# Splitting each expert dot in two, with half of the token operand in PSUM

## The edit

The token operand of the dots is 1024 wide. Its first half is copied into PSUM bank 3, its second half into a smaller `hn` in SBUF. Each dot becomes two of 512 with a result each; `whole_dots` adds the two results once per head, and the GELU reads the sum. Bank 3 is made free for this: key scores, turned picks and turned coefficients move into bank 2, which the queries now use with 256 columns; so a query waits for the scores of the head before it and for the picks and coefficients to have been read, where the key scores alone waited for these before.

```diff
 def slots():
-                u_at[r0 + S] = take("u", UR, ("dots_done", r0 + S + 1))
+                u_at[r0 + S] = take("u", UR, ("dots_done", 2 * (r0 + S + 1)))
...
-        hn = sb("hn", [P, D])
+        hn = sb("hn", [P, BW])
...
-        dots = sb("dots", [P, 2, TOPK])
+        dots = sb("dots", [P, 2, 2, TOPK])
+        whole = sb("whole", [P, 2, TOPK])
...
 def query(j, part):
                 w.wait_ge("qT_copied", queries_asked(j))
+                if part == 0:
+                    w.wait_ge("sc_copied", j)
...
-                        m = mm(bank(2, 2 * P * half, 2 * P * half + P * both), src[:, a, half * P:(half + 1) * P],
+                        m = mm(bank(2, P * both * half, P * both * (half + 1)), src[:, a, half * P:(half + 1) * P],
...
 def key_scores(j):
-                    m = mm(bank(3, k * P, (k + 1) * P), q, keys[:, 2 * h + k, :])
+                    m = mm(bank(2, k * P, (k + 1) * P), q, keys[:, 2 * h + k, :])
...
 def peer(l, S):                                # TensorE
                     if k in (8, 9) and asks((j + LEAD) // PH):
+                        w.wait_ge("it_done", j // 2 + 1)
+                        w.wait_ge("spread_done", j // 2)
                         query(j + LEAD, k - 8)
...
 def gelu(j):
-                w.wait_ge("dots_done", TOPK * (j + 1))
+                w.wait_ge("whole_done", j + 1)
                 w.wait_ge("coef_done", j)
-                nc.scalar.activation(gl[:], dots[:, j % 2, :], ACT.Gelu).then_inc(s["gelu_done"], 1)
+                nc.scalar.activation(gl[:], whole[:, j % 2, :], ACT.Gelu).then_inc(s["gelu_done"], 1)
...
 def tile_begins(n):
-                w.wait_ge("dots_done", P * n)
-                v.tensor_copy(hn[:], ps[:, 4 * BW:6 * BW]).then_inc(s["hn_done"], 1)
+                w.wait_ge("dots_done", 2 * P * n)
+                ch.inc(v.tensor_copy(bank(3), bank(4)))
+                v.tensor_copy(hn[:], bank(5)).then_inc(s["hn_done"], 1)
+                ch.wait()
...
 def dot(row):
-                v.tensor_tensor_reduce(u, u, hn[:], 1.0, 0.0, ALU.mult, ALU.add,
-                                       dots[:, j % 2, k:k + 1]).then_inc(s["dots_done"], 1)
+                v.tensor_tensor_reduce(u[:, 0:BW], u[:, 0:BW], bank(3), 1.0, 0.0, ALU.mult, ALU.add,
+                                       dots[:, j % 2, 0, k:k + 1]).then_inc(s["dots_done"], 1)
+                v.tensor_tensor_reduce(u[:, BW:D], u[:, BW:D], hn[:], 1.0, 0.0, ALU.mult, ALU.add,
+                                       dots[:, j % 2, 1, k:k + 1]).then_inc(s["dots_done"], 1)
+
+            def whole_dots(j):
+                w.wait_ge("dots_done", 2 * TOPK * (j + 1))
+                w.wait_ge("gelu_done", j - 1)
+                v.tensor_tensor(whole[:, j % 2, :], dots[:, j % 2, 0, :], dots[:, j % 2, 1, :], ALU.add).then_inc(s["whole_done"], 1)
...
 def peer(l, S):                                # VectorE
+                if k == 0 and 0 < i <= heads:
+                    whole_dots(j - 1)
```

More of the change, by code:

```diff
@@ L553, in hybrid_dit_peer @@
             "m_evac m_done mt_mm mT_done y_read var_m std_m x_mid ht_mm hT_done hn_done keys_in "
-            "qT_copied sc_mm sc_copied top_done exp_done idx_done gate_done it_mm it_done dots_done gelu_done "
+            "qT_copied sc_mm sc_copied top_done exp_done idx_done gate_done it_mm it_done dots_done whole_done gelu_done "
             "coef_done ct_mm spread_done v_used f_read var_e std_e x_new x_out v_chain a_chain").split()}
@@ L1141, in by_picks @@
                 for c in range(4):
-                    m = mm(bank(3, o, o + PAIR)[32 * c:32 * c + 32, :], src,
+                    m = mm(bank(2, o, o + PAIR)[32 * c:32 * c + 32, :], src,
                            ident[:].rearrange("p (i c) -> p c i", c=4)[:, c, :])
@@ L1440, in copy_qT @@
                 w.wait_ge("sc_mm", j)
-                got = bank(2).rearrange("p (a b) -> p a b", b=2 * P)
+                second = asked_with(n)
+                wide = P if second is None else 2 * P
+                got = bank(2, 0, 2 * wide).rearrange("p (a b) -> p a b", b=wide)
                 m = nc.scalar.copy(qT_sb[:], got[:, :, 0:P])
-                second = asked_with(n)
                 if second is not None:
@@ L1451, in copy_scores @@
                 w.wait_ge("top_done", j - 1)
-                nc.scalar.copy(flat(sc[j % 2]), bank(3, 0, 2 * P)).then_inc(s["sc_copied"], 1)
+                nc.scalar.copy(flat(sc[j % 2]), bank(2, 0, 2 * P)).then_inc(s["sc_copied"], 1)
             def exp_top(j):
@@ L1922, in turn_picks @@
                 w.wait_ge("v_used", PAIR * (pair - 2))
-                v.tensor_scalar(idxT[:, pair % 3, :], bank(3, 2 * P, 2 * P + PAIR), float(ORDER[pair // 4][0] * EXPERTS), None,
+                v.tensor_scalar(idxT[:, pair % 3, :], bank(2, 2 * P, 2 * P + PAIR), float(ORDER[pair // 4][0] * EXPERTS), None,
                                 ALU.add).then_inc(s["it_done"], 1)
@@ L1929, in spread_pair @@
                 w.wait_ge("v_used", PAIR * (pair - 1))
-                c4 = bank(3, 2 * P + PAIR, 2 * P + 2 * PAIR)
+                c4 = bank(2, 2 * P + PAIR, 2 * P + 2 * PAIR)
                 o = spread[:, pair % 2].rearrange("p i n -> p (i n)").rearrange("p (i n) -> p i n", n=32)
```

## The program it belongs to

```python
def blk(xb):                                             # 128 tokens
    q = (xb @ w_pq).reshape(PEER_BLOCK, PEER_HEADS, 2, half)
    s = jnp.einsum('thpd,hpnd->thpn', q, sub_keys)
    s1, i1 = lax.top_k(s[:, :, 0], PEER_TOPK)
    s2, i2 = lax.top_k(s[:, :, 1], PEER_TOPK)
    ...                                                  # the best 16 of 16 x 16 sums
    g = jax.nn.softmax(top, axis=-1)
    u = jnp.take(u_tab, expert, axis=0)
    v = jnp.take(v_tab, expert, axis=0)
    a = gelu(jnp.einsum('td,thkd->thk', xb, u)) * g
    return jnp.einsum('thk,thkd->td', a, v)
```

## The kernel as it stood

| | |
|---|---|
| median of three runs | 4708.84 us (4695.65 to 4709.34) |
| span of the profiled execution | 4811.2 us |
| the profiled execution's own time | not listed apart from its span |
| PE busy | 3263.2 us, 68% |
| DVE (VectorE) busy | 2772.9 us, 58%, 7116 instructions |
| ACT busy | 820.5 us, 17% |
| POOL busy | 2788.6 us, 58%, of which 2785 us are 2560 gathers |
| DMA | 1747.67 MB, mean 363 GB/s over the span |
| DMA, 600 to 3000 us | 372, 389, 401, 393 GB/s in four stretches of 600 us |
| DMA, 3800 to 4400 us | 385 GB/s |
| chain that ended last | PE 31%, POOL 24%, DMA 19%, issue 12%, DVE 7% |

### One profiled run, no edit

The page is one execution under the profiler, slowest core; times in us unless marked ns, Lnnn a source line. Parts: engine busy times, 40 slices in busy tenths (PEclk is TensorE's granted clock), DMA queues, the critical chain, the costliest instruction groups (busy, mean ns, idle before and its releaser), DMA issues.

```text
span 4811.2 us, 49686 instructions
## 1 busy us (share of the span) xinstructions
PE 3263.2 (68%) x17568; PEld 1676.2 (35%) x17568; DVE 2772.9 (58%) x7116; ACT 820.5 (17%) x1948; POOL 2788.6 (58%) x2575
## 2 busy tenths in 40 slices
PE   7778788987677976656754778668697745544333
PEld 4443345444354443322322433345343322221100
DVE  1136657556576567446765653286656666666652
ACT  1112122222012122101120120220311112010100
POOL 0004656456567666557777665035666676777775
PEclk9889888998798998867876889788898767766666
DMA  5759999899999999999999999379999999999998
GB/s 207 247 208 367 410 376 404 345 350 387 361 404 381 409 392 383 407 409 401 405 391 375 399 390 404 140 257 398 367 393 398 390 395 354 403 387 382 373 367 313
DMA packets 502166, 1747.67 MB, mean 363 GB/s; under 512 B 55072, under 2 KB 75808, under 8 KB 501664
## 3 DMA queue, kind: packets, MB, share of 16 engines
q0 software_dynamic: 368640, 1342.34, 72.0%
q1 hardware_dynamic: 115616, 389.05, 21.2%
q10 hardware_dynamic: 17664, 13.11, 0.8%
HBM read 1729.08 MB, written 15.20 MB: 363 GB/s over the span
## 4 chain that ended last, share of the span: by engine, by line
PE 31%; POOL 24%; DMA 19%; issue 12%; DVE 7%; another core or an unknown queue 3%; ACT 2%; SPq 0%; POOLq 0%; DVEq 0%; ACTq 0%
PE ps L827 30%; DMA vr<-in_v_tab,idxT 13%; POOL vr L800 12%; POOL ur L787 11%; DVE ur L1829 2%; DMA wring<-in_w_mod 2%; PE ps L830 1%; DMA wring<-in_w_gb 1%; DMA wring<-in_w_qkv 1%; DMA ur<-in_u_tab,idx 1%; DVE mx L1700 1%; DMA wring<-in_w_pq 1%; DMA wring<-in_w_out 0%; ACT arena L1276 0%
## 5 line engine op out<-in xcount | busy, mean ns | idle before, releaser
L1829 DVE CUSTOM_DVE_ANT_0 ur<-ur,hn 128x1024 f32<-128x1024 f32 x1280 | 1562.8, 1221 | 877.5 <-DMA ur<-in_u_tab,idx 753.2
L787 POOL DMA_INDIRECT ur<-in_u_tab,idx x1280 | 1372.4, 1072 | 1052.0 <-DVE idx L1912 462.6
L800 POOL DMA_INDIRECT vr<-in_v_tab,idxT x1256 | 1390.1, 1107 | 936.5 <-PE ps L827 521.2
L827 PE MATMUL ps<-vr,spread 128*32 128x512 f32 x5024 | 895.3, 826 | 870.6 <-DMA vr<-in_v_tab,idxT 778.7
L827 PE MATMUL ps<-wring,arena 128*128 128x512 f32 x2272 | 1067.1, 619 | 106.0 <-DMA wring<-in_w_qkv 36.6
L827 PEld LDWEIGHTS ps<-wring,arena 128*128 128x128 f32 x2272 | 431.2, 197 | 674.3 <-issue 601.2
L827 PEld LDWEIGHTS ps<-vr,spread 128*32 128x32 f32 x5024 | 181.6, 134 | 1362.5 <-issue 1360.6
L827 PE MATMUL ps<-hT,wring 128*128 128x128 f32 x2560 | 343.1, 294 | 39.4 <-DMA wring<-in_w_pq 33.9
L827 PEld LDWEIGHTS ps<-hT,wring 128*128 128x128 f32 x2560 | 327.9, 208 | 117.6 <-issue 76.8
L830 PE MATMUL ps<-ident,arena 128*128 128x128 f32 x896 | 157.4, 311 | 117.2 <-ACT arena L1367 39.6
L827 PE MATMUL ps<-arena,wring 128*128 128x258 f32 (+1 forms) x960 | 225.9, 396 | 11.2 <-issue 7.1
(11 more groups left out here) (173 smaller groups left out, 2781.9 us busy)
## 6 DMA issues: line engine op xcount, KB each, us to landing
wring<-in_w_gb SPq DMA_DIRECT2D x232, 512.0 KB
wring<-in_w_pq SPq DMA_DIRECT2D x160, 512.0 KB
wring<-in_w_mod SPq DMA_DIRECT2D x96, 512.0 KB
wring<-in_w_out SPq DMA_DIRECT2D x80, 512.0 KB
wring<-in_w_qkv SPq DMA_DIRECT2D x68, 512.0 KB
wring<-in_w_conv SPq DMA_DIRECT2D x60, 512.0 KB
ur<-in_u_tab,idx POOLq DMA_INDIRECT x1280
vr<-in_v_tab,idxT POOLq DMA_INDIRECT x1256
```

The costliest lines, as they stand in the source:

```text
L787: nc.gpsimd.indirect_dma_start(u, None, u_rows, bass.IndirectOffsetOnAxis(ap=idx[:, at:at + 1], axis=0)).then_inc(landed, 16)
L800: nc.gpsimd.indirect_dma_start(v, None, v_rows, bass.IndirectOffsetOnAxis(ap=idxT[:, pair % 3, i:i + 1], axis=0)).then_inc(landed, 16)
L827: return nc.tensor.matmul(o, lhsT, rhs, start=first, stop=last, skip_group_check=True)
L1829: v.tensor_tensor_reduce(u, u, hn[:], 1.0, 0.0, ALU.mult, ALU.add, dots[:, j % 2, k:k + 1]).then_inc(s["dots_done"], 1)
```

## Timing with the edit

The edit hardly moved the run time (-0.24%).

The changed kernel takes 4694.16 us (median of 20 runs, 4688.66 to 4702.78) against 4706.24 us (20 runs, 4695.65 to 4716.25): ratio 0.9976, 95% interval 0.9970 to 0.9982. That is 12 us or a quarter of a per cent faster, where 61 us were forecast.

The account below looks back on a forecast made before the run. It took the DMA, near 410 GB/s, and the engine issuing the gathers to bound the kernel. Half of some 200 us of room, 100 us, minus 35 us for VectorE gave 65 us net: 4645 us, range 4575 to 4740.

Parts of the forecast that it names:

- the DMA ceiling: While the gathers run, the DMA bounds the kernel at near 410 GB/s, which caps the gain.
- some stretches are paced by the issue of gathers: From 4000 to 4050 us, 35 gathers plus about 0.3 us of issue each fill the 50 us, at only 377 GB/s.
- only a dot with both operands in SBUF holds a gather up: Assumed without a row; with the first half's operand in PSUM, the exposed window per dot falls from 1.22 to about 0.69 us.
- some 250 us less of POOL time: Gathers' excess over 0.94 us each, about 380 us, falls to about a third as the exposed window shortens.
- VectorE pays: Two halves and two accumulator reads make 1.54 us against 1.30 per dot, 300 us, plus 20 us of sums; 35 us counted.
- 385 to 389 GB/s leave some 200 us: Room below the DMA ceiling over gather stages of about 3800 us; half of it, 100 us, counted as gain.
- the earlier wait of the queries: The wait of the queries, made earlier by the change, is mostly over when it is met; no size given.

Follow-up runs that it names:

- the first profile: The kernel before the change, unchanged, as first profiled: span 4811.2 us, against a median of 4706.24 us in its timed runs.
- the second profile: The kernel before the change, profiled again with no edit: measured 4708.81 us, span 4707.1 us.

## Afterwards

### Why the prediction was wrong in size

The direction was right, and so was the mechanism on POOL; the size was five times too large. The main cause of the small result: in the gather stages the transfers set the pace, so the time that POOL no longer spends held up becomes waiting for a buffer. With the gathers 231 us shorter, the idle time before them grew by 222 us, and the end came 12 us earlier. When every gather of `v_tab` brought half as many values, the same change was worth 178 us instead of 12.

- Predicted: the DMA ceiling stands near 410 GB/s, and some stretches are paced by the issue of gathers. The ceiling held: in the six windows of 450 or 600 us, no profile of a kernel with gathers of full width passes 406 GB/s. That POOL paces much of the rest did not hold. The row of the first profile that it was read from, 377 GB/s from 4000 to 4050 us, has a DMA share, the mean busy share of the 16 DMA engines, of 0.99 too: POOL had no gap there, but neither had the transfers. Nor did the 20 us at 410 GB/s from which the ceiling was taken show a ceiling by themselves, as POOL had no gap there either (15.43 us of gathers and 16 x 0.3 us).
- Predicted: only a dot with both operands in SBUF holds a gather up. Borne out. In the second profile of the kernel before, of 1062 gathers that began between a dot's recorded start and end 910 took longer than 0.97 us, among them all 580 that began 0.1 to 1.0 us after the start. In the changed kernel, of 495 that began inside a half with an operand in PSUM none did, and of 531 that began inside a half with both in SBUF 362 did. The Trainium skill says so, in "SBUF — State Buffer", section "Who interferes with whom": a VectorE instruction with two SBUF inputs contends with a GpSimd instruction that reads SBUF. The trace agrees, with 910 of 1062 against 0 of 495. The prediction misread one size: the held gather that begins at 3925.07 us in the first profile ends 0.81 us after the dot's recorded end (3927.05 and 3926.24), not 0.89.
- Predicted: some 250 us less of POOL time. Right in size: 262 us against the first profile, 231 us against the second. Yet PSUM, to which the prediction put all of it down, is not the whole of it. With the dots split and both operands left in SBUF the gathers' excess over 0.94 us already fell from 348 to 185 us, since a gather gets in between two halves; half the operand in PSUM took it to 117 us.
- Predicted: VectorE pays 0.24 us a dot, 300 us, and 35 us of it reach the end. The term was mis-sized: I added the accumulator reads, but their records overlap the dots'. From the start of a dot to the next VectorE instruction it was mostly 1.15 us and is 1.22 us, so 0.07 x 1280, about 90 us, and VectorE is busy some 105 us longer than in the second profile of before (2775.3 to 2879.8 us). How much of that reaches the end was not measured by itself.
- Predicted: 385 to 389 GB/s leave some 200 us below the ceiling, of which half, 100 us, is gained. This is the step that failed, twice over. The first profile's execution was 105 us longer than the median of the runs, and its DMA rates lower than usual: what six windows of 3450 us lacked to 410 GB/s comes to 202 us there, and to 111 us in a second profile of the same kernel, 4707.1 us long. And of that room POOL's release takes a small part, not half: the changed kernel still lacks 96 us by the same sum. From 600 to 1200 us the DMA stands at 385 GB/s before, 387 after and 388 in a kernel whose undivided dots read PSUM and hold hardly any gather up (21 us in all), so there the gathers were not what the transfers waited for. The DMA share said so, 0.99 to 1.02 in all six windows of that second profile, where the rate seemed to leave room.
- Predicted: the earlier wait of the queries, which share a PSUM bank with the key scores now, is mostly over when it is met. No cost was seen: a kernel with the same shared bank and the same waits, but one undivided dot with its second operand in PSUM throughout, took 4678.09 us, 0.47% less than before. What the waits cost by themselves was not isolated.

Left open: the kernel with that undivided dot is 16 us faster than the changed one, with 96 us less of hold and some 105 us less work on VectorE. Which of the two counts was not separated. An estimate: there 327 us less of hold gained 28 us, so if the gain goes by the hold removed, the change's 231 us are worth 20 us, and VectorE's added work then takes some 8 us of them, where 100 and 35 us were predicted. Nor do the kernels with halved gathers tell whether it is the bytes that count or how soon each transfer lands, as halving eases both.

### What to carry to other kernels

Before counting on an engine's release, see what its freed time runs into: here 222 of 231 us came back as waits for buffers, and the same change paid 178 us instead of 12 when the transfers were lighter. Hold the profiled execution's length beside the timed median before taking headroom from its rates; here an execution 105 us longer showed 202 us of room, and an ordinary one 111 us. Read the DMA's busy share beside its rate: at 385 GB/s it was 0.99 already. And cost a divided instruction by the distance between starts in the timeline, not by the sum of the recorded durations.

### What the runs showed of the hardware

The hold goes one way. In the second profile of the kernel before, a gather held up behind a dot with two SBUF operands ends 0.81 us after the dot's end (median), of the 0.94 us that it takes alone, so it is stopped near its own start. A gather that began as little as 0.01 us ahead of the dot keeps its 0.94 us, and the dot is hardly slowed either: 996 dots that began during a gather took 1.221 us on average, the other 284 took 1.225 us, and the longest among the 14 that began within 0.03 us after a gather's start took 1.254 us. The Trainium skill, in section "SBUF: two separate sides" of "SBUF — State Buffer", calls the shared port pair an exclusive lock: whichever of a VectorE instruction with two SBUF inputs and a GpSimd instruction that reads SBUF starts first has it for the whole instruction, and the other fully blocks. The trace bears that out for gathers behind dots and not for dots behind gathers, and the measurement decides; in which part of its 0.94 us a gather reads SBUF no record here shows.

Halving the width of half the gathers, those of `v_tab`, lowered the bytes by 19% (1747.67 to 1412.13 MB) and the time of the kernel before by 3% only, with the DMA's mean rate falling from 371 to 309 GB/s.
